# Feature-major projections ordered by halves of the contraction

## What was changed

Before, a chunk waited for both of its units and ran one block after another over the full contraction. After, it takes both PSUM banks at once, runs all column blocks over the first four contraction blocks with the first unit, signals `weights_used`, and runs all column blocks again over the last four with the second. The first unit of such a chunk is therefore counted by `weights_used` and no longer by the chunk's last bank. The first matmul into each bank carries the start flag, the last one the stop flag.

```diff
@@ unit_counted
     if name in OUT_BANKS:
         return (name, i + 1) in CHUNK_AT or (u % 2 == 0 and (name, i) != ("ffn_down", FB // ROWS))
-    return name in TOKEN_MAJOR and u % 2 == 0
+    return u % 2 == 0
@@ feature_chunk
                 n = CHUNK_AT[name, i]
-                w = [unit(n, half, lambda a: as_cols(a, 4)) for half in range(2)]
-                for g in range(chunk_width(n) // (2 * P)):
-                    b = take_bank(name, 2 * i + g)
-                    for j in range(2):
-                        c = slice((2 * g + j) * P, (2 * g + j + 1) * P)
-                        for k in range(KB):
-                            if ready is not None and (g, j, k % 2) == (0, 0, 0):
-                                ready(k // 2)
-                            last = product(b[:, j * T:(j + 1) * T], [a[:, k % 4, c] for a in w[k // 4]],
-                                           [xr[:, h, k, :] for h in range(2)], k == 0, k == KB - 1)
-                    last.then_inc(bank_filled, 1)
+                blocks = chunk_width(n) // (2 * P)
+                banks = [take_bank(name, 2 * i + g) for g in range(blocks)]
+                for half in range(2):
+                    w = unit(n, half, lambda a: as_cols(a, 4))
+                    for g in range(blocks):
+                        for j in range(2):
+                            c = slice((2 * g + j) * P, (2 * g + j + 1) * P)
+                            for k in range(4):
+                                if ready is not None and (g, j, k % 2) == (0, 0, 0):
+                                    ready(2 * half + k // 2)
+                                last = product(banks[g][:, j * T:(j + 1) * T], [a[:, k, c] for a in w],
+                                               [xr[:, h, 4 * half + k, :] for h in range(2)],
+                                               (half, j, k) == (0, 0, 0), (half, j, k) == (1, 1, 3))
+                        if half == 1:
+                            last.then_inc(bank_filled, 1)
+                    if half == 0:
+                        last.then_inc(weights_used, 1)
```

## The computation

```python
def conformer_conv(x, w_in, w_dw, b_dw, ln_g, ln_b, w_out):
    a, gate = jnp.split(x @ w_in, 2, axis=-1)
    u = a * jax.nn.sigmoid(gate)
    u = _causal_depthwise_conv(u, w_dw) + b_dw
    u = jax.nn.silu(_layer_norm_2(u, ln_g, ln_b))
    return u @ w_out

def short_gated_conv(x, w_in, w_conv, w_out):
    b_gate, c_gate, h = jnp.split(x @ w_in, 3, axis=-1)
    y = b_gate * _causal_depthwise_conv(c_gate * h, w_conv)
    return y @ w_out

def swiglu(x, w_gate, w_up, w_down):
    return (jax.nn.silu(x @ w_gate) * (x @ w_up)) @ w_down
```

## The kernel as it stood

| | |
|---|---|
| median of 3 runs | 1825.6 us (1825.24 to 1828.12) |
| the profiled execution's own time | 1824.22 us |
| its span in the trace | 1822.4 us |
| TensorE matmul busy | 1726.5 us (95%) |
| VectorE busy | 1410.9 us (77%) |
| ScalarE busy | 1043.6 us (57%) |
| feature-major matmuls (128x256) | 3 x 864 |

### One profiled run, no edit

One profiled execution on the slowest core, in us unless ns is written; L12 is line 12 of the kernel. 1 busy time (PEld: TensorE's weight loads), 2 busy tenths in 40 slices (PEclk: granted clock), 3 DMA queues, 4 the chain that ended last, 5 costly groups with the idle time before them and its releaser, 6 DMA issues.

```text
span 1822.4 us, 23827 instructions
## 1 busy us (share of the span) xinstructions
PE 1726.5 (95%) x9346; PEld 1470.9 (81%) x9346; DVE 1410.9 (77%) x1239; ACT 1043.6 (57%) x840; POOL 53.6 (3%) x44
## 2 busy tenths in 40 slices
PE   2999989998989999998999999999999999999996
PEld 2988778878779997996888887888878888888885
DVE  7786656675975554777988878989888898898896
ACT  2344444553243333434777768777777777777773
POOL 0000012000000000001000000000000000000110
PEclk8999999999989999898999999999999999999998
DMA  9688254714737564654999999999999999999993
GB/s 365 214 336 303 101 187 143 274 56 151 203 142 265 198 254 162 207 199 153 387 404 375 392 377 368 371 375 389 380 372 375 374 383 387 373 393 376 372 400 122
DMA packets 220461, 531.22 MB, mean 291 GB/s; under 512 B 10288, under 2 KB 16704, under 8 KB 220096
## 3 DMA queue, kind: packets, MB, share of 16 engines
q1 hardware_dynamic: 213312, 514.53, 77.0%
q10 hardware_dynamic: 5712, 10.41, 1.6%
q0 software_dynamic: 1328, 4.73, 0.7%
HBM read 521.94 MB, written 16.09 MB: 295 GB/s over the span
## 4 chain that ended last, share of the span: by engine, by line
PE 74%; DVE 4%; ACT 1%; issue 1%; POOL 0%; DVEq 0%; POOLq 0%; ACTq 0%
PE psum L817 23%; PE psum L819 23%; PE psum L818 23%; PE psum L1202 1%; PE psum L1093 1%; DVE units L1706 1%; DVE R L2063 0%; PE psum L1046 0%; PE psum L1171 0%; PE psum L1161 0%; POOL root_out L1655 0%; PE psum L1064 0%; PE psum L914 0%; PE psum L1130 0%; PE psum L1054 0%
## 5 line engine op out<-in xcount | busy, mean ns | idle before, releaser
L1706 DVE TENSOR_TENSOR units<-ring,units 128x2048 fp32r<-128x2048 f32 x451 | 1013.8, 2278 | 199.2 <-ACT units L1329 134.7
L1580 ACT CAST units<-ring 128x2048 fp32r<-128x2048 f32 x332 | 633.8, 1916 | 210.9 <-PE psum L819 210.9
L817 PE MATMUL psum<-units,xr 128*128 128x512 f32 x1120 | 442.6, 395 | 6.2 <-DVE units L1706 2.8
L819 PE MATMUL psum<-units,xr 128*128 128x512 f32 x1120 | 437.4, 391 | 0.0
L818 PE MATMUL psum<-units,xr 128*128 128x512 f32 x1120 | 436.6, 390 | 0.0
L1329 ACT CAST units<-ring 128x2048 fp32r<-128x2048 f32 (+1 forms) x119 | 218.6, 1881 | 217.1 <-PE psum L819 189.2
L817 PE MATMUL psum<-units,H 128*128 128x512 f32 x696 | 273.6, 393 | 4.4 <-DVE H L1706 4.4
L819 PE MATMUL psum<-units,H 128*128 128x512 f32 x696 | 271.6, 390 | 0.0
L818 PE MATMUL psum<-units,H 128*128 128x512 f32 x696 | 271.5, 390 | 0.0
L817 PE MATMUL psum<-xr,units 128*128 128x256 f32 x864 | 248.9, 288 | 7.3 <-DVE xr L1706 3.8
L817 PEld LDWEIGHTS psum<-units,xr 128*128 128x128 f32 x1120 | 210.8, 188 | 51.7 <-issue 5.2
(11 more groups left out here) (271 smaller groups left out, 994.0 us busy)
## 6 DMA issues: line engine op xcount, KB each, us to landing
ring<-in_moe_w_gate SPq DMA_DIRECT2D x112, 1024.0 KB, 8.8
ring<-in_moe_w_up SPq DMA_DIRECT2D x112, 1024.0 KB, 8.8
ring<-in_moe_w_down SPq DMA_DIRECT2D x112, 1024.0 KB, 7.7
ring<-in_mod_w SPq DMA_DIRECT2D x12, 2048.0 KB, 10.1
ring<-in_ret_w_in SPq DMA_DIRECT2D x11, 2048.0 KB, 9.3
ring<-in_fox_w_in SPq DMA_DIRECT2D x8, 2048.0 KB, 8.1
ring<-in_sc_w_in SPq DMA_DIRECT2D x6, 2048.0 KB, 8.2
ring<-in_ffn_w_gate SPq DMA_DIRECT2D x5, 2048.0 KB, 8.3
```

The lines of the kernel that those rows point to most:

```text
L817: mm(dst, left[0], right[0], start=first, stop=False)
L819: return mm(dst, left[1], right[0], start=False, stop=last)
L1580: nc.scalar.copy(*expert_unit_parts(q, j, half, 0)).then_inc(unit_high, 1)
L1706: return v.tensor_tensor(dst, src, high.bitcast(F32), ALU.subtract)
```

## Forecast, written ahead of the run

The prediction took TensorE to be the bound inside the feature-major chunks. To 1825.6 us it added 2.2 us for a later convolution start and zero for the other chunks, giving 1827.8 us, range 1824.8 to 1830.3.

## Timing with the edit

Change in run time: +0.17%.

| | before | after |
|---|---|---|
| median | 1825.49 us (14 runs) | 1828.11 us (14 runs) |
| ratio | | 1.0017, 95% interval 1.0009 to 1.0024 |
| span of the profiled execution | 1822.4 us | 1825.1 us |

The kernel became slower: by 0.17% by the recorded ratio, whose interval is 1.6 to 4.4 us, and by 2.6 us (0.14%) by the medians.

A forecast was written before the change was run, and what follows sets the result against it.

The forecast's parts named there:

- The first block fills at three quarters of a chunk: Feature-major chunks: the first two column blocks, one PSUM bank, fill at three quarters instead of the middle, 2.8 us between.
- the 2.2 us: End of the second conformer chunk: TensorE's next stage, the convolution, starts at about 477.0 instead of 474.76, 2.2 us later.
- The strongest way to a clear slowdown: TensorE's longer pause at the second conformer chunk's end drops its clock: 1.7 us more, 1829.5 us; chance of slower 0.22.
- the prediction's sum: Whole kernel: 1825.6 + 2.2 = 1827.8 us, with zero for retention, forget-gate, feed-forward and short-convolution chunks.

## Looking back

### Why the prediction was right

The main cause of the slowdown is one chunk: the last one of the conformer's value half. Its first bank is full later, so VectorE's first multiplication begins at 471.11 instead of 469.00, the 4.49 us of low units behind it end past the chunk's end, and TensorE, which waits for the second multiplication, starts its convolution 2.1 us later; another 0.9 us were lost inside the convolution. Ordered by halves alone in the kernel before, it took the time to 1.0019 of before (1.0008 to 1.0029); put back alone in the changed kernel, it brought the time to 1.0002 (0.9993 to 1.0011).

- **TensorE is the bound inside the chunks, so the early release of the first unit buys nothing.** Right. A stretch of chunks holds 169 matmuls in 20.00 us before and after, and with all chunks but that one ordered by halves the time is that of before.
- **ScalarE would not use the release in most chunks, since it empties the second block first.** Wrong in extent, and without effect on the sum. ScalarE empties a block in 12 of the 28 chunks; in the other 16 VectorE does. In the conformer's value chunks its cast of the first half came forward by 5.8 us (445.17 instead of 450.96), and VectorE was through with those low units 1.3 us earlier. It then idled 3.31 us for the later bank.
- **The first block fills at three quarters of a chunk, and work behind it on VectorE passes the delay on.** Right, within 0.2 us. The sum, from the full bank at 471.1 over two multiplications and the low units between them, gave 477.0 for TensorE's start on the convolution; it was 476.86, against 474.76 before. VectorE started the first multiplication at 471.11 (forecast 471.1) and put 4.49 us of low units between it and the second. VectorE works its program in order, so the low units could not use the 3.31 us ahead of the bank. The Trainium skill, "DVE: scalar operands, raw-bit mode, write accounting and state across instructions", section 5, calls its queue one in-order queue; the idle time in this trace agrees.
- **The following convolution is serial, so the 2.2 us are kept.** Right in direction, 0.9 us short. The convolution reads shifted copies (strips) of the multiplication's result, which go out to memory and come back. From its start to the transposition behind it the stage took 23.35 us instead of 22.41. TensorE, after a 3 us pause, ran at 0.50 of its clock for about 3 us: 320 matmuls took 19.20 us, against 17.52 us for as many in the kernel with that chunk put back. A pause of 1.3 us ahead of the last two of the six blocks, in which the strips are what TensorE waited for as far as the trace shows, shrank to nothing behind the slower matmuls, and one of 0.5 us ahead of the last block came up: 1.7 - 1.3 + 0.5 is the 0.9.
- **The strongest way to a clear slowdown, a fall of the clock after the longer pause, 1.7 us more.** It happened: the prediction's sum puts at nothing what the traces price at about 0.9 us here. The 1.7 us of slower matmuls are there (19.20 less 17.52), but about 0.9 us of them reached the stage's end; this is an estimate from the kernels before and after, whose strips came equally late (last one issued 10.1 and 10.0 us behind the convolution's start). With the one chunk alone by halves the half clock lasted about 6 us and the same part of the stage took 24.59 us, 2.2 more than before, so the price varies with the trace. Filling the pause with five matmuls kept the clock full and the part still took 23.02 us, but in that trace the strips were 1.9 us later and TensorE waited 1.89 us for them, so it does not price the fall.
- **What the prediction did not see** is that second dependency on the same multiplication. The strips of block pair 2 leave for memory right behind the first multiplication, and those of the last pair follow them in the same queue, so the later bank also made all strips later by 2 us: the last eight were issued from 483.20 instead of 481.23. With the low units moved ahead of both multiplications TensorE's wait ahead of the convolution was 0.86 us again, but it waited 2.16 us behind the second block, by inference for strips, and the clock fell behind that; the time was 1.0029 of before, of which the stage explains only about half. Moving VectorE's work alone is no repair.

The forecast of 1827.8 us for 1828.11 us measured rests on the 2.2 us. The stage itself lost 3.0 us, 2.1 in the wait and 0.9 in the fall of the clock that the sum left out, so it is partly luck that the forecast is met within 0.3 us: the interval of the measured loss, 1.6 to 4.4 us, cannot tell 2.2 from 3.0.

### What to carry to other kernels

Turning a loop inside out so that an input is freed early makes every output but the last ready later. Look for consumers that handle the outputs in order with other work between them: here that turned the shift into 2.1 us, even though the last output was ready at the same moment. Look also for transfers that start on the first output, which become later with it. And an early release pays only if someone on the path waits for it; here TensorE, the bound, had its next unit ready anyway.

### What the runs showed of the hardware

- In the convolution, a pause of TensorE of 3.0 us was followed by a granted clock of 0.50 for about 3 us in one trace and about 6 us in another, and one of 2.2 us by about 3 us at half clock; behind pauses of 0.9, 1.3 and 1.9 us the clock stayed at 1.00. With five matmuls on constants in the 3 us pause, 2.3 us long and ending 0.8 us before TensorE's restart, it stayed at 1.00 too.
- A fall of the clock made 320 matmuls 1.7 us longer, but, by an estimate from two traces, the stage only 0.9 us, because a wait for transfers went away under the slower matmuls. A fall is to be priced by what TensorE would have waited for otherwise. Single traces do not settle it: with the clock held full the transfers were 1.9 us later in one trace, as much as TensorE then waited.
- Executions of one kernel differ by several us: the kernel before took 1821.78 to 1829.24 us in 20 runs, with a mean clock of 0.975 to 0.984. A difference of 3 us needs many runs or stretches of the trace counted from a common event.
